# Overflow branch behind the first expert group, down biases in that group, last expert's loads interleaved

### Which function is being tuned?

```
logits = hf @ w_router + b_router;  top_logit, top_e = top_k(logits, 4);  gate = softmax(top_logit)
for every expert e, over the tokens that chose it:
    glu = xb @ w_gate[e] + b_gate[e];  lin = xb @ w_up[e] + b_up[e]
    y   = clamped_swiglu(glu, lin) @ w_down[e] + b_down[e]
    out[token] += gate * y
out = rms_norm(h + out) * final_norm_g
```

### What does the change do?

It does four things.

- The flag read, the branch and the overflow rounds move, on every engine, from between groups 6 and 7 to between groups 0 and 1.
- The eight matmuls of the down biases move from ahead of expert 3 in group 7 to ahead of expert 3 in group 0; the wait for the transposed gates moves with them.
- The last expert uses the order of the others on the queue. On TensorE: gate/up half 0, scatter, transposes, gate/up half 1, transposes, down half 0, down half 1. Its gate and up units are loaded in alternating pieces (2 pieces each for half 0, 4 each for half 1), down in 2 and 4 pieces.
- Units 9 and 10, the first that reuse slots (those of units 0 and 1), come in four pieces each instead of two, each asked for as the chunks under it are used.

```diff
-        LAST_ORDER = [(0, 0), (1, 0), (2, 0), (0, 1), (1, 1), (2, 1)]
-        FIRST_PIECES = {SPARE + 1: 2, SPARE + 2: 2}
-        LAST_PIECES = {UPE * EG - 3: 2, UPE * EG - 2: 2, UPE * EG - 1: 4}
+        FIRST_PIECES = {SPARE + 1: 4, SPARE + 2: 4}
+        LAST_PIECES = {UPE * (EG - 1) + i: n for i, n in enumerate((2, 2, 4, 4, 2, 4))}
...
             body(0, 0, first_round, True, False)
-            with eng.Fori(1, GROUPS - 1) as n:
-                body(n, n, first_round, False, False)
             eng.wait_ge(over_ready, 1)
             more = eng.value_load(over[0:1, 0:1], min_val=0, max_val=1)
             with eng.If(more > 0):
...
+            with eng.Fori(1, GROUPS - 1) as n:
+                body(n, n, first_round, False, False)
             body(GROUPS - 1, GROUPS - 1, first_round, False, True)
...
-            for piece in range(2):
+            for piece in range(4):
+                if piece < 3:
+                    sp.wait_ge(first_round.gu_used, piece + 1)
+                else:
+                    sp.wait_ge(first_round.h_full, 1)
                 for v in FIRST_PIECES:
-                    sp.wait_ge((first_round.gu_used, first_round.h_full)[piece], 1)
-                    load(v, v // UPE, first_round, True, ORDER, piece, 2)
+                    load(v, v // UPE, first_round, True, piece, 4)
...
+                if last:
+                    for pair in ((0, 1), (2, 3), (4,), (5,)):
+                        units = [per - UPE + i for i in pair]
+                        for v in units:
+                            unit_left(v - NSLOT, k * EG, z)
+                        for piece in range(LAST_PIECES[units[0]]):
+                            for v in units:
+                                load(v, n * EG + EG - 1, z, False, piece, LAST_PIECES[v])
...
-                        if nh == 0 and c == 3:
+                        if nh == 0 and c in (1, 3, 5):
                             ins.then_inc(z.gu_used, 1)
...
+                    if first and j == EG - 1:
+                        pe.wait_ge(gT_done, 1)
+                        down_biases()
                     if last and j == EG - 1:
-                        down_biases()
                         gate_up(j, 0, v)
                         scatter(j - 1)
                         hidden_T(j, 0)
-                        down(j, 0, v + 2)
-                        gate_up(j, 1, v + 3)
+                        gate_up(j, 1, v + 2)
                         hidden_T(j, 1)
+                        down(j, 0, v + 4)
                         down(j, 1, v + 5)
                         continue
...
-                if first:
-                    pe.wait_ge(gT_done, 1)
```

More of the change, by code:

```diff
@@ L407, in _, with load @@
             mats = [A[k] for k in ("w_gate", "w_up", "w_down")]
-            def load(v, e, z, first=False, order=ORDER, piece=0, count=1):
-                m, q = order[v % UPE]
+            def load(v, e, z, first=False, piece=0, count=1):
+                m, q = ORDER[v % UPE]
                 home, done, _ = home_of(v, z, first)
@@ L471, in body @@
             def body(n, k, z, last=False):
-                for v in range(per):
+                for v in range(per - UPE if last else per):
                     unit_left(v - NSLOT, k * EG, z)
[L474 to L482, removed]
+                    load(v, n * EG + v // UPE, z)
+                if last:
[6 more added lines that the diff above has]
+                                load(v, n * EG + EG - 1, z, False, piece, LAST_PIECES[v])
             sp.wait_ge(over_ready, 1)
@@ L494, in _ @@
                 sp.nop()
+            with sp.Fori(1, GROUPS - 1) as n:
+                body(n, n, first_round)
             body(GROUPS - 1, GROUPS - 1, first_round, True)
```

### Where does the old version spend its time?

One profiled execution on the slowest core, in us unless ns is written; L12 is line 12 of the kernel. 1 busy time (PEld: TensorE's weight loads), 2 busy tenths in 40 slices (PEclk: granted clock), 3 DMA queues, 4 the chain that ended last, 5 costly groups with the idle time before them and its releaser, 6 DMA issues.

```text
span 1284.8 us, 16094 instructions
## 1 busy us (share of the span) xinstructions
PE 1181.3 (92%) x6655; PEld 597.3 (46%) x6655; DVE 414.5 (32%) x821; ACT 261.0 (20%) x461; POOL 20.8 (2%) x44
## 2 busy tenths in 40 slices
PE   6999999998999999899899988989998899979996
PEld 5888888987533333233233323323332233324331
DVE  5689454566412221121122112111222121122122
ACT  5556354445310010010001000100100010001001
POOL 4000000000000000000000000000000000000000
PEclk9999999999999999999999999999999999998998
DMA  9665433696499999999999999999999999999992
GB/s 282 181 206 176 156 114 122 225 338 248 206 392 401 429 427 427 428 428 428 428 429 428 428 429 427 430 427 430 427 429 428 430 427 430 427 428 426 428 423 91
DMA packets 77351, 458.13 MB, mean 357 GB/s; under 512 B 4348, under 2 KB 47432, under 8 KB 52344
## 3 DMA queue, kind: packets, MB, share of 16 engines
q1 hardware_dynamic: 76368, 455.10, 86.9%
q0 software_dynamic: 848, 2.33, 0.6%
q10 hardware_dynamic: 88, 0.02, 0.0%
HBM read 456.39 MB, written 1.05 MB: 356 GB/s over the span
## 4 chain that ended last, share of the span: by engine, by line
PE 66%; DMA 26%; DVE 4%; ACT 2%; issue 2%; SPq 0%; POOL 0%; DVEq 0%; POOLq 0%; ACTq 0%
DMA ring<-in_w_up 25%; PE bank L1783 23%; PE bank L1805 13%; PE bank L1391 7%; PE bank L1414 5%; PE bank L1464 5%; PE bank L1746 3%; PE bank L1736 2%; PE bank L1796 1%; PE bank L1526 1%; DVE ring L908 1%; ACT ring L602 1%; DMA ring<-in_w_in 1%; PE bank L1759 1%; PE bank L1503 1%
## 5 line engine op out<-in xcount | busy, mean ns | idle before, releaser
L1783 PE MATMUL bank<-ring,reg_a 128*64 128x512 f32 x2032 | 476.9, 607 | 44.1 <-DMA ring<-in_w_up 43.2
L1783 PEld LDWEIGHTS bank<-ring,reg_a 128*64 128x64 f32 x2032 | 158.1, 140 | 343.5 <-issue 273.5
L1805 PE MATMUL bank<-ring,reg_g 128*64 128x512 f32 x1024 | 240.4, 624 | 22.9 <-DVE reg_g L1311 22.4
L1285 DVE COPY reg_t<-bank 128x512 f32<-128x512 f32 x32 | 22.1, 692 | 612.5 <-PE bank L1783 612.5
L1805 PEld LDWEIGHTS bank<-ring,reg_g 128*64 128x64 f32 x1024 | 74.8, 143 | 167.0 <-issue 141.7
L579 ACT ACTIVATE reg_t<-bank 128x512 f32<-128x512 f32 x64 | 38.2, 598 | 418.9 <-PE bank L1783 219.4
L908 DVE SCALAR_TENSOR_TENSOR ring<-ring 128x2048 f16<-128x2048 f32 x36 | 82.3, 2290 | 46.4 <-ACT ring L602 46.4
L862 ACT ACTIVATE reg_g<-reg_g 128x256 f32<-128x256 f32 x64 | 26.7, 417 | 316.5 <-DVE reg_g L1302 316.5
L602 ACT ACTIVATE ring<-ring 128x2048 f16<-128x2048 f32 x36 | 68.5, 1908 | 17.4 <-PE bank L1464 6.8
L1391 PE MATMUL bank<-reg_a,ring 128*128 128x256 f16 x576 | 66.5, 279 | 2.6 <-DVE reg_a L916 2.6
L1746 PE MATMUL bank<-reg_t,reg_g 64*128 64x512 f32 x256 | 63.6, 615 | 5.6 <-ACT reg_t L579 5.6
(11 more groups left out here) (256 smaller groups left out, 789.8 us busy)
## 6 DMA issues: line engine op xcount, KB each, us to landing
ring<-in_w_gate SPq DMA_DIRECT2D x62, 2048.0 KB, 25.8
ring<-in_w_up SPq DMA_DIRECT2D x62, 2048.0 KB, 29.5
ring<-in_w_down SPq DMA_DIRECT2D x62, 2048.0 KB, 27.0
ring<-in_w_in SPq DMA_DIRECT2D x24, 1024.0 KB, 5.7
ring<-in_w_branch_gate SPq DMA_DIRECT2D x8, 1024.0 KB, 5.7
ring<-in_w_xkv SPq DMA_DIRECT2D x4, 1024.0 KB, 5.1
ring<-in_w_mix_out SPq DMA_DIRECT2D x4, 1024.0 KB, 7.0
ring<-in_w_up SPq DMA_DIRECT2D x4, 1024.0 KB, 15.6
```

The source lines that it names most:

```text
L1783: ins = mm(pt[nh][col:col + 64, :], xg[:, c, j * SLOTS:(j + 1) * SLOTS], loaded(v + i, C, c), start=(c == 0), stop=(c == C - 1))
L1805: ins = mm(pt[2][64 * nh:64 * nh + 64, :], actT[:, 4 * i + c, :], w[:, nh * 512:(nh + 1) * 512], start=(i == 0 and c == 0), stop=(i == 1 a ...
```

### What were the times without the change?

| | |
|---|---|
| median of 3 runs | 1285.48 us |
| the profiled execution's own time | 1286.76 us |
| its span in the trace | 1284.8 us |
| mean granted TensorE clock | 0.976 |
| TensorE busy (matmul) | 1181.3 us, 92% |
| VectorE busy | 414.5 us, 32% |
| moved by DMA | 458.13 MB, mean 357 GB/s |
| TensorE idle at L1783, ended by weight loads | 43.2 us |
| chain that ended last | PE 66%, DMA 26%, DVE 4%, ACT 2%, issue 2% |

### Did it help?

The kernel needs nearly the same time, 0.48% less.

The changed kernel took 1279.54 us (median of 5 runs, 1277.77 to 1281.19) against 1285.51 us for the kernel before; the ratio is 0.9952, 95% interval 0.9938 to 0.9967. It is faster by 6.0 us, where 13 us were forecast and 1279 us was the upper end of the range.

What follows compares the result with a forecast made beforehand. The weight stream bounds the kernel from 416 us on, but TensorE work bounds the tail until the last landing. About 12 us off the tail plus 1 us for the start pieces: 1285.5 - 13 = 1272.5 us, range 1267.5 to 1279.

Steps and rivals of the forecast that it cites:

- In group 0 the biases and the branch: Group 0: they cost TensorE about 9 us, where it soon waits for weights anyway with several units in flight; counted as nothing.
- The branch stop ahead of group 7: Flag read and branch ahead of group 7: the stop goes, but leaving the loop may keep some; 3.5 of 5.3 us.
- the last landing: End of the weight stream, shortly before 1260 us: a floor 15 us under the present end, so 12 us fit.
- The new order of the last expert: Last expert: two TensorE waits for VectorE's activation, about 2.4 us each, hide under other matmuls; 4.8 us gained.
- The biases: Tail in group 7: the down biases come off TensorE's path there; 3.6 us gained.
- The four pieces at the start: Start of the stream: 1 MB starts before the two gathers, stream an estimated 2.4 us earlier; counted as 1 us.
- The rival of the prediction: Group 0 stop delays slot releases, stream slips 9 us, waits in finer last pieces eat the rest: 1287 us; slower 0.03.

### Why was the prediction right in direction and too large?

The main cause of the outcome: in the last expert the new order saves 8.2 us on the path to the end, and most of what the other parts should have added is lost because the branch, moved behind group 0, stops TensorE 9.3 us there and leaves the weight stream dry for 7.9 us. By the medians that place of the branch costs 5.8 us, of which up to 2.0 us may belong to a lower clock early in group 0 (see what is left open). In the two profiles the last expert's first gate and up matmuls start 2.1 us later than before (1243.19 instead of 1241.05), although 3.6 us of biases and 5.3 us of stop ahead of them are gone. With the branch put back ahead of group 7, and nothing else changed, the kernel took 1273.8 us; with no branch at all 1273.7 us; with the branch between groups 3 and 4 also 1273.7 us. The changed kernel took 1279.5 us, the kernel before 1285.5.

**"In group 0 the biases and the branch cost TensorE about 9 us ... several units are in flight, so I count nothing."** This is the step that failed. Two things were not measured. First the stop: the 5.3 us seen ahead of group 7 became 5.05 + 4.24 us behind group 0, and TensorE ran at a granted clock of 0.50 (the lower level, 1.2 GHz) from 460 to 470 us, so the first eight gate and up matmuls took 3.58 us instead of 2.04. With the biases ahead of them, 12.9 us of TensorE time and the slow clock moved into that group, not 9. Second the depth of the queue: the last load asked for ahead of the stop landed after 23.1 us, the next one could be asked for only after 26.6 us, and 7.9 us of stream were lost (in the kernel before the two requests lay 14.0 us apart). In later groups the same figure is 31.4 us, and there a stop of 8.0 us (branch between groups 3 and 4) cost the stream nothing. The kernel is bound by that stream through every later group, so what it loses early it never regains: the load that left at 1099.7 us left at 1106.3.

The Trainium skill's page "Runtime: NRT & Kernel Launch", section "Instruction fetch mechanics", says that a taken branch to code outside the fetched pages has to fetch it before the engine goes on. The traces agree in so far as the stop of 5 to 6 us follows the branch to wherever it is put and vanishes with it, in all but the kernel before with a shorter one of 1.7 to 4.4 us close behind; what was fetched in them no run here shows.

**The branch stop ahead of group 7 counted as 3.5 of 5.3 us gained.** It did vanish whole, as the trace shows; falling out of the loop into new code cost nothing visible. But it was worth nothing that these runs resolve: with the stop there (5.7 + 1.7 us) the kernel took 1273.8 us (1271.4 to 1276.3 in four runs), without any branch 1273.7 us. Without the stop TensorE reaches the weights of the second and third experts of group 7 before they have landed, and waits 8.2 us in all from 1120 us on instead of 2.7; it does so too (8.8 us) with the biases still ahead of the last expert. The prediction let only the last landing, near 1260 us, be the floor, and an earlier landing was one already: TensorE waited for it until 1217 us without a branch and until 1226 us in the changed kernel. A stop that stands on the chain that ended last isn't worth its length when a landing follows close behind it.

**The new order of the last expert counted as 4.8 us.** The mechanism held, the size did not: it is 8.2 us (from the end of gate/up half 0 to the end of the span 36.7 us before, 1248.07 to 1284.8, and 28.5 us after, 1250.06 to 1278.6). The two waits for VectorE are 4.8 us of it. The other 3.5 us are the down matmuls. Each half used to start behind a stand of 2.4 us or more, and took 5.20 and 5.38 us; the two halves back to back take 7.04 us. The chain of the kernel before (start, length, what) and its granted clock in the table by stage (stretch, length, busy time, clock, DMA share, GB/s) show it:

```profile
1241.05 7.02 PE bank L1783 x32
...
1253.00 5.20 PE bank L1805 x16
```

```profile
1253.00:1258.00 5.00, 5.00 (x16) 1.56 (x18) 0.00 (x0) 0.00 (x0) 0.00 (x0) 0.68 0.80 325
1258.00:1265.00 7.00, 7.00 (x34) 2.11 (x30) 0.00 (x0) 0.00 (x0) 0.00 (x0) 1.00 0.04 16
1269.00:1274.00 5.00, 5.00 (x16) 1.40 (x16) 0.00 (x0) 0.00 (x0) 0.00 (x0) 0.66 0.00 0
```

Sixteen matmuls of down fill 5 us at 0.68 and 0.66; 34 matmuls, nearly all gate and up, fill 7 us at 1.00. The number was on the page (a clock of 0.83 over 1250 to 1260) and was not used. The Trainium skill's page "TensorE: Matmul & The Clock Gate", Part 1, says that throttled is the default state of the array and that activity lifts it; the rows agree, as the clock is down behind the stands and full in the dense row. It doesn't fall behind every stand: in group 7, behind 3.2 us for VectorE, the 32 down matmuls took 8.78 us in the kernel before and 7.09 us in the one with the branch put back. With the old order and pieces put back alone the kernel took 1290.6 us (1286.9 to 1292.4 in ten runs), more than the kernel before: order and pieces of the last expert are what makes the change pay.

**The biases counted as 3.6 us gained.** They leave the tail, but with the branch where the change puts it they deepen the dry stretch (7.9 us with them in group 0, 2.6 us without): with the biases back ahead of the last expert the kernel took 1279.9 us, the same. What they are worth with the branch elsewhere was not run by itself. The sum fits their full length, though that is only an argument: 8.2 us of the last expert and 3.6 us of biases are 11.8 us, and with no branch or with the branch between groups 3 and 4 the kernel lies 11.8 us under the one before.

**The four pieces at the start counted as 1 us.** They are worth nothing measurable: with two pieces again the kernel took 1280.0 us. The first bytes come 4.2 us earlier, but the stream then pauses for slot releases, and by 370 us only 0.07 MB more have moved than before the change.

**The rival of the prediction**, that the stop behind group 0 delays releases while the queue is shallow and the stream slips by 9 us, was the true mechanism (a dry stretch of 7.9 us, a load that leaves 6.6 us later), held for unlikely; its second half, waits in the last pieces that eat the rest, did not come.

Left open: how much of the 5.8 us between the changed kernel and the ones with the branch elsewhere is the branch's. From 370 to 400 us the stream carried 383 GB/s in the kernel before, 391 in the changed one, 399 in the two with the start or the last expert put back, and 418 to 420 in the four with the branch or the biases moved or no branch. The traces show what goes with it. The first down matmuls of group 0, from about 367 us on, took 8.78 us in the kernels with 383 to 399 GB/s and 7.09 us in those with 418 to 420 (granted clock from 370 to 375 us 0.79 to 0.89 against 1.00), and the slots behind them come free later. First the changed kernel, then the one with the branch ahead of group 7:

```profile
366.84 8.78 PE bank L1811 x32
```

```profile
366.57 7.09 PE bank L1811 x32
```

That is worth (419 - 391) x 30 / 428 = 2.0 us of stream, an estimate, in a place that those edits hardly touch. With the 7.9 us of the dry stretch it accounts for nearly all of the 10.3 us by which the load at 1106.31 leaves later than in the kernel with the branch ahead of group 7 (1095.98). Whether chance or the chip decides this clock no run shows: the four kernels with the full clock were measured on one chip, the two with the start or the last expert put back on another. The profiled executions of the kernels with the branch ahead of group 7 and with no branch also lie 2.4 and 2.2 us under their medians, so times compared across two profiles are good to some 2 us, an estimate from these two gaps; the dry stretch of 7.9 us, seen in all three kernels that have the branch behind group 0 and the biases in it (8.1 and 8.5 us in the other two), stands clear of that.

### What carries over to other kernels?

- Before work or a stop is moved to where an engine "waits anyway", read the slack of the stream there: the time from the last request ahead of it to its landing, against the longest time until the next release with the stop added. Measured from request to request, 26.6 us against a landing after 23.1 lost 7.9 us, 24.9 against 25.4 lost 2.6 us, and 25.1 against 31.4 lost nothing. So a stop that only just fits already costs: leave some microseconds between.
- In a kernel bound by its stream, put unavoidable stops where the queue reaches furthest ahead. Time taken off the tail pays only until the next landing.
- A short stand of TensorE can cost more than its own length; read the duration of the same matmuls behind it.

### What did the runs show of the hardware that was not expected?

- The same branch stopped TensorE for 5.26 us (kernel before), 5.05 + 4.24 us (behind group 0; 5.32 + 2.33 us there with the biases back in the tail), 5.72 + 2.28 us (between groups 3 and 4) and 5.72 + 1.71 us (ahead of group 7, in the kernel with the branch put back). The second stop comes 7 to 17 matmuls behind the first and was absent from the chain of the kernel before.
- In the old order of the last expert, sixteen down matmuls behind a stand of 2.4 us took 5.20 to 6.42 us, where half of a block of 32 without a stand is 3.52 us. A stand doesn't always do it: the 32 down matmuls behind VectorE's activation in the first expert of a group took 8.78 us in some executions and 7.09 us in others, at the same place.
- The rate of the stream fell over the last four microseconds ahead of the last landing, from 360 to 16 GB/s, and came back about one microsecond behind the next request.
- Once full, and outside the dry stretch, the stream held 424 to 431 GB/s in every slice of 32 us from 416 us up to 1216 us, in all eight kernels.
